# The down projection of a SwiGLU block as 2x2 block products of seven over 14 of its 22 inner chunks

### What does this kernel compute?

```python
def swiglu(h, w_gate, w_up, w_down):        # D_MODEL 1024, D_FF 2816 = 22 x 128
    return (jax.nn.silu(h @ w_gate) * (h @ w_up)) @ w_down

h = modulate(rms_norm(x, ffn1_norm_g[l]), sh1, sc1)
x = x + 0.5 * g1[:, None, :] * swiglu(h, ffn1_w_gate[l], ffn1_w_up[l], ffn1_w_down[l])
...
h = modulate(rms_norm(x, ffn2_norm_g[l]), sh3, sc3)
x = x + 0.5 * g3[:, None, :] * swiglu(h, ffn2_w_gate[l], ffn2_w_up[l], ffn2_w_down[l])
```

### Which lines change?

A pass's down projection (all but the very last pass of the program) works on pairs of output blocks, four pairs (`dp`), by the two token tiles. Of the 22 inner chunks the first 14 are taken as seven pairs, even and odd; for them seven products of seven matmuls each stand in place of eight, with sums of weights made by GpSimd (`dsum`, four operations of 128x896 bf16 for each pair of output blocks) and sums of activations made by VectorE (`dt1`, `dt2`, once a pass). The other 8 chunks are multiplied plainly onto the same PSUM banks (`rest`), four times 8 matmuls for a pair. Two ScalarE copies and two VectorE additions for each pair carry partial results between banks. The down weights are now one block of 14 chunks and one of 8 for each output block. The next pass's first weight sums stand earlier in the order, and the loads for the modulation vectors stand only in the gate and up part.

```diff
-GF = 11
+NPL = 14
+NPR = 7
+    if what in ("dsum", "da", "d2", "d6", "dp", "dc", "dd", "de"):
+        _, p, pr, dp = ix[0]
+        return [("wd", p, pr, i // 2, 2 * dp + i % 2, 0) for i in {"dsum": (0, 1), "da": (0,), "d2": (0,), "d6": (), "dp": (2, 3), "dc": (1, 2),
+                                                                    "dd": (1, 3), "de": (3,)}[what]]
...
+        for dp in range(KP):
+            if dp > 0:
+                yield "da", v(dp)
+                yield "d2", v(dp)
+                yield from some(djobs, 1)
+                yield "d6", v(dp)
+                yield "dp", v(dp), nn, NPL, NFC
...
+            yield "dc", v(dp), nn
...
+            if dp + 1 < KP:
+                yield "dsum", v(dp + 1)
+            elif after:
+                yield "wsum", (after[0], after[1], 0)
+            yield "dd", v(dp), nn
...
+            yield "de", v(dp), nn
...
+    def rest(self, name, v, i, ti, j0, j1):
...
+        pe.wait_ge(*k.on("w", "wd", p, pr, 1, 2 * dp + i, 0))
...
+        for j in range(j0, j1):
+            x = self.onto(k.bank(name, v), w[:, j - NPL, :], k.abuf(j, ti), j == NFC - 1)
...
+    def da(self, v):
+        pe, k = self.pe, self.k
+        _, p, pr, dp = v
+        pe.wait_ge(*k.on("w", "wd", p, pr, 0, 2 * dp, 0))
...
+        self.seven(k.bank("e", v), k.wdq(v, 0, 0), lambda i: k.abuf(2 * i, 0), True).then_inc(*self.tile("e1", v))
+        pe.wait_ge(*k.on("ds1", v))
+        self.room("f", v)
+        self.seven(k.bank("f", v), k.dsum(0), lambda i: k.abuf(2 * i, 1), True).then_inc(*self.tile("f5", v))
...
+    def d6(self, v):
...
+        pe.wait_ge(*k.on("seed", v))
+        pe.wait_ge(*k.on("ds2", v))
...
+    def dc(self, v, nn):
...
+        pe.wait_ge(*k.on("fadd", v))
...
+        self.seven(k.bank("k", v), k.wdq(v, 1, 0), lambda i: k.tmat(pr, 1, i), False).then_inc(*self.tile("k7", v))
+        pe.wait_ge(*k.on("ds4", v))
+        self.seven(k.bank("f", v), k.dsum(2), lambda i: k.abuf(2 * i + 1, 1), False).then_inc(
+            *k.inc("pe_tile", ("mm", "f3", v), ("free", "w", "wd", p, pr, 0, 2 * dp, 0)))
+        self.rest("f", v, 0, 1, NPL, NFC).then_inc(*k.inc("pe_tile", ("mm", "c12", v), ("free", "w", "wd", p, pr, 1, 2 * dp, 0)))
...
+    def dsum(self, v):
+
+        pool, k = self.pool, self.k
+        _, p, pr, dp = v
+        for i in range(2):
+            pool.wait_ge(*k.on("w", "wd", p, pr, 0, 2 * dp + i, 0))
+        if dp == 0:
+            pool.wait_ge(*k.on("mm", "f3", (p, pr, NFC - 2)))
+        else:
+            pool.wait_ge(*k.on("mm", "f3", ("d", p, pr, dp - 1)))
+        a11, a12, a21, a22 = k.wdq(v, 0, 0), k.wdq(v, 0, 1), k.wdq(v, 1, 0), k.wdq(v, 1, 1)
+        s1, s2, s4 = (k.dsum(i) for i in range(3))
+        pool.tensor_tensor(out=s1, in0=a21, in1=a22, op=ALU.add).then_inc(*k.inc("pool_ds", ("ds1", v)))
+        pool.wait_ge(*k.on("ds1", v))
+        pool.tensor_tensor(out=a21, in0=a11, in1=a21, op=ALU.subtract)
+        pool.tensor_tensor(out=s2, in0=s1, in1=a11, op=ALU.subtract).then_inc(*k.inc("pool_ds", ("ds2", v)))
+        pool.wait_ge(*k.on("ds2", v))
+        pool.tensor_tensor(out=s4, in0=a12, in1=s2, op=ALU.subtract).then_inc(*k.inc("pool_ds", ("ds4", v)))
...
```

More of the change, by code:

```diff
@@ L191 @@
 oSQ = oS
-assert oA >= oHS + 12288 + 3072 and oWS[2] + 3072 <= oS and oWS[1] + 3072 <= T_RS
+assert oA >= oHS + 12288 + 3072 and oWS[2] + 6 * NPR * 128 <= oS and oWS[1] + 3072 <= T_RS
 VP = 2080
@@ L303, in hsums, with wd, wdq, dsum @@
         return self.sb(oHS + i * KP * 1024, BF16, KP * TW, (KP, TW))
-    def wd(self, p, pr, g, dc, again):
-        return self.sb(self.w("wd", p, pr, g, dc, again), BF16, GF * 128, (GF, 128))
+    def wd(self, p, pr, g, dc, again=0):
+        n = (NPL, NFC - NPL)[g]
+        return self.sb(self.w("wd", p, pr, g, dc, again), BF16, n * 128, (n, 128))
+    def wdq(self, v, i, h):
+        _, p, pr, dp = v
+        return self.sb(self.w("wd", p, pr, 0, 2 * dp + i, 0) + h * NPR * 256, BF16, NPR * 128)
+    def dsum(self, i):
+        return self.sb(oWS[2] + i * NPR * 256, BF16, NPR * 128)
+    def apair(self, i, n, odd, ti):
+        return strided(self.sb(oA + (2 * (2 * i + odd) + ti) * 1024, BF16, (n - 1) * 2048 + TW), 0, [[2048, n], [1, TW]])
+    def tsum(self, pr, m, i, n=1):
+        if m < 2 and i == 5 or (m, i) == (0, 6):
+            at = oWS[1] + ((0, i - 5), (1, 2))[m][1] * 1024
+            return strided(self.sb(at, BF16, n * TW), 0, [[TW, n], [1, TW]])
+        if (m, i) in ((1, 4), (1, 6)):
+            at = oWS[0] + (i // 6) * 1024
+        else:
+            dc, ti = {0: lambda: (2 * i, 0) if i < 4 else (0, 1),
+                      1: lambda: (2 * i + 2, 1) if i < 3 else (1, 0),
+                      2: lambda: (2 * i + 3, 0) if i < 3 else (2 * i - 5, 1)}[m]()
+            at = oH + (dc * T + (2 * pr + ti) * TW) * 2
+        return strided(self.sb(at, BF16, (n - 1) * 2 * T + TW), 0, [[2 * T, n], [1, TW]])
+    def tmat(self, pr, m, i):
+        v = self.tsum(pr, m, i)
+        return strided(v, 0, [[1, TW]])
     def wmod(self, i):
@@ L445, with pass_above @@
 kS, kC, kF = 0, 1, 2
+def pass_above(p, pr):
+    b, l, f = p
+    if pr == 1:
+        return p, 0
+    if f == 1 or (b, l) == (0, 0):
+        return None
+    return ((b, 0, 1) if l == 1 else (b - 1, 1, 1)), 1
 def weights_of(step):
@@ L553, in walk @@
                 yield from ffn_walk(p, 1, n[2], n[3], [[]] * 4 + norm_jobs(n[3], 0, 1) + sq_jobs(new, 0) + sq_jobs(new, 1),
[L554 removed]
+                                    norm_jobs(new, 0, 1), none, (), ((b + 1, 0, 0), 0, new))
             else:
[L556 removed]
+                yield from ffn_walk(p, 1, n[2], n[3], [], norm_jobs(n[3], 0, 1), none, (), None, True)
     assert not mods, mods
@@ L583, in norm_jobs, with ffn_walk @@
     return jobs
-def ffn_walk(p, pr, n, nn, jobs, djobs, mod, at, dat, after, last=False):
+def ffn_walk(p, pr, n, nn, jobs, djobs, mod, at, after, last=False):
     jobs, djobs = list(jobs), list(djobs)
@@ L595, in q, with v @@
         return p, pr, fc
+    def v(dp):
+        return "d", p, pr, dp
     after_last = 0 if after else 1
@@ L602, in down, with done @@
             t = 2 * pr + ti
[L603 to L618, removed]
+            if ti == 0:
+                yield "sq", nn, t, dc
+                if dc > 0:
+                    yield "sa", nn, t, dc
+            elif dc > 4:
+                for d in range(3 * dc - 15, min(3 * dc - 12, DC)):
+                    yield "sq", nn, t, d
+                    if d > 0:
+                        yield "sa", nn, t, d
+    def done(dc, ti):
+        yield "sq", nn, 2 * pr + ti, dc
+        if ti == 1 and 0 < dc < DC - after_last:
+            yield "sa", nn, 2 * pr, dc
+        if ti == 0 and dc > 1:
+            yield "sa", nn, 2 * pr + 1, dc - 1
     for fc in range(NFC):
@@ L624, in ffn_walk @@
             yield "fc", q(fc - 1)
+        if fc + 1 == NFC and not last:
+            yield "dsum", v(0)
         if fc + 1 < NFC and (fc > 0 or (p, pr) == ((0, 0, 0), 0)):
@@ L632, in ffn_walk @@
             yield from mod()
-    assert not jobs
+        if not last:
+            if fc % 2 == 1 and 3 <= fc <= 2 * NPR + 1:
+                yield "dt1", p, pr, fc // 2 - 1
+            if fc + 2 == NFC:
+                yield "dt2", p, pr, 0
+            if fc + 1 == NFC:
+                yield "dt2", p, pr, 1
+    assert not jobs
+    if not last:
+        yield "da", v(0)
+        yield "fc", q(NFC - 1)
+        yield "d2", v(0)
+        yield "fd", q(NFC - 1)
+        yield "dt2", p, pr, 2
+        yield "dp", v(0), nn, NPL, NPL + 4
+        yield "d6", v(0)
+        yield "dp", v(0), nn, NPL + 4, NFC
+        yield from done(0, 0)
+        yield "dt2", p, pr, 3
+        for dp in range(KP):
[5 more added lines that the diff above has]
+                yield "dp", v(dp), nn, NPL, NFC
+                yield from done(2 * dp, 0)
+                yield from some(djobs, 2)
+            yield "dc", v(dp), nn
+            yield from done(2 * dp, 1)
+            if dp == 0:
+                yield from some(djobs, 1)
+            if dp + 1 < KP:
[3 more added lines that the diff above has]
+            yield "dd", v(dp), nn
+            yield from done(2 * dp + 1, 0)
+            if dp + 1 < KP:
+                yield from some(djobs, 2)
+            elif after:
+                yield "fa", (after[0], after[1], 0)
+                yield "wsum", (after[0], after[1], 1)
+            else:
+                yield "sa", nn, 2 * pr, DC - 1
+            yield "de", v(dp), nn
+            yield from done(2 * dp + 1, 1)
+            if dp < 2:
+                yield from some(djobs, 2)
+            if dp == 2:
+                yield from some(djobs, len(djobs))
+                if after:
+                    yield "hs", after[0], after[2], after[1]
+        if not after:
+            yield "d3", p[:2]
+            yield "st", nn, 2 * pr
+        yield "sa", nn, 2 * pr + 1, DC - 1
+        return
     yield from down(0, 0, 0, 10)
```

(192 more changed lines are left out.)

42 lines of the change are left out of this document (25 added, 17 removed).

### What did one profiled run look like?

How to read it: one execution, slowest core, us unless ns; L and a number is a source line. 1 busy time by engine, 2 the same in 40 slices (tenths; PEclk the granted TensorE clock), 3 DMA queues, 4 the chain that set the end, 5 groups by cost and what they waited for, 6 DMA issues and landing times.

```text
span 5588.2 us, 87900 instructions; the slowest of 8 cores (5577.5 to 5588.2 us)
## 1 busy us (share of the span) xinstructions
PE 5381.8 (96%) x26549; PEld 2474.6 (44%) x27066; DVE 3485.1 (62%) x6220; ACT 2193.8 (39%) x3499; POOL 680.1 (12%) x1082
## 2 busy tenths in 40 slices
PE   5999999999999999999999999999999999999998
PEld 2444444444444444444444444444444444444443
DVE  5565657755656565675675656677556555667665
ACT  4333433433333343343443334344333333434433
POOL 0111301010110130000000012000000002100000
PEclk8999999999999999999999999999999999999999
DMA  7654434355554443544664441234445444133456
GB/s 153 106 97 100 79 66 90 79 102 88 90 101 81 101 73 67 106 72 83 131 145 80 81 94 34 55 80 73 83 80 85 82 79 90 31 59 76 80 89 129
DMA packets 167056, 484.74 MB, mean 87 GB/s; under 512 B 16592, under 2 KB 16848, under 8 KB 166608
## 3 DMA queue, kind: packets, MB, share of 16 engines
q0 software_dynamic: 131040, 410.12, 42.4%
q1 hardware_dynamic: 35568, 68.99, 3.7%
HBM read 847.16 MB, written 33.55 MB: 158 GB/s over the span
## 4 chain that ended last, share of the span: by engine, by line
PE 89%; DVE 4%; issue 3%; DMA 1%; ACT 1%; SPq 0%; DVEq 0%; another core or an unknown queue 0%; ACTq 0%; POOL 0%; POOLq 0%
PE ps L943 33%; PE ps L1017 21%; PE ps L1190 6%; PE ps L963 5%; PE ps L955 5%; PE ps L1049 4%; PE ps L1264 3%; PE ps L1063 3%; PE ps L1121 2%; PE ps L1208 2%; PE ps L1200 1%; PE ps L1083 1%; DMA arena<-wmodt 1%; PE ps L1036 1%; DVE arena L1822 1%
## 5 line engine op out<-in xcount | busy, mean ns | idle before, releaser
L943 PE MATMUL ps<-arena 128*128 128x512 bf16 x8792 | 2036.7, 379 | 33.6 <-DVE ps L1679 16.3
L943 PEld LDWEIGHTS ps<-arena 128*128 128x128 bf16 x8960 | 875.1, 98 | 1091.7 <-issue 43.8
L1017 PE MATMUL ps<-arena 128*128 128x512 bf16 x5517 | 1223.9, 379 | 8.9 <-DMA arena<-wd 2.5
L1017 PEld LDWEIGHTS ps<-arena 128*128 128x128 bf16 x5632 | 550.1, 98 | 665.4 <-issue 5.3
L1343 ACT ACTIVATE arena<-arena 128x512 f32<-128x512 f32 x448 | 279.7, 627 | 931.2 <-DVE arena L1589 618.7
L1708 DVE SCALAR_TENSOR_TENSOR arena<-ps,arena 128x512 f32<-128x512 f32 x256 | 192.2, 751 | 620.9 <-PE ps L1017 611.8
L1685 DVE TENSOR_TENSOR ps<-ps,arena 128x512 f32<-128x512 f32 x352 | 246.2, 699 | 475.5 <-PE ps L943 467.0
L1467 ACT ACTIVATE arena<-ps,arena 128x512 f32<-128x512 f32 x384 | 253.7, 686 | 521.3 <-PE ps L943 518.5
L2049 POOL DMA_DIRECT2D arena<-wgu x352 | 186.1, 530 | 2098.0 <-PE ps L943 1727.4
L1370 ACT ACTIVATE ps<-ps 128x512 f32<-128x512 f32 x352 | 204.9, 582 | 570.5 <-PE ps L955 536.5
L1190 PE MATMUL ps<-arena 128*128 128x512 bf16 x1642 | 404.8, 380 | 1.1
(11 more groups left out here) (141 smaller groups left out, 5601.5 us busy)
## 6 DMA issues: line engine op xcount, KB each, us to landing
arena<-wgu POOLq DMA_DIRECT2D x352, 512.0 KB, 6.1
arena<-wd POOLq DMA_DIRECT2D x262, 352.0 KB, 5.0
arena<-wmodt POOLq DMA_DIRECT2D x80, 512.0 KB, 6.5
arena<-wmg POOLq DMA_DIRECT2D x64, 384.0 KB, 6.0
arena<-xT SPq DMA_DIRECT2D x64, 256.0 KB, 13.1
xs<-arena SPq DMA_DIRECT2D x16, 1024.0 KB, 4.5
arena<-xs SPq DMA_DIRECT2D x16, 1024.0 KB, 18.7
outT<-arena SPq DMA_DIRECT2D x16, 1024.0 KB, 8.0
```

The source lines that it names most:

```text
L943: return self.pe.matmul(out, lhsT=lhsT, rhs=rhs, start=False, stop=last, skip_group_check=True)
L1017: x = pe.matmul(ps, lhsT=k.wd(p, pr, g, dc, again)[:, j % GF, :], rhs=k.abuf(j, ti), start=j == 0, stop=j == NFC - 1)
```

### How long did it take before?

| what | value |
|---|---|
| times of three runs, us | 5592.21, 5853.81 (median), 6099.47 |
| the profiled execution's own time, us | 5589.75 |
| its span on the slowest core, us | 5588.2 |
| TensorE matmuls, busy us (share), count | 5381.8 (96%), 26549 |
| VectorE, busy us (share) | 3485.1 (62%) |
| ScalarE, busy us (share) | 2193.8 (39%) |
| GpSimd, busy us (share) | 680.1 (12%) |
| share of TensorE in the chain that ended last | 89% |
| of it the down projection's line L1017 | 21% |

### Did it help?

The edit cost 7.2% of the run time.

The changed kernel is slower: it takes 5990 to 5994 us where the kernel before takes 5592 to 5594 us, a ratio of 1.072 (95% interval 1.070 to 1.073). Some executions of both kernels take longer, with a lower granted clock on the cores of one die, which is why the median given for before lies higher; they are left out of the ratio and of all that follows. The profiled execution took 5994.01 us, against 5589.75 before.

The account below looks back on a forecast made before the run. TensorE was taken to bound the kernel where the change acts, with waits on a GpSimd load-and-sum chain added: 5590 - 92 - 12 + 243 + 15 = 5744 us. Predicted 5740 us, range 5560 to 5900.

Parts of the forecast that it names:

- Matmuls removed: Down projection: 81 matmuls replace 88 per pair of output blocks, 420 fewer at 0.219 us, 92 us less.
- The step that failed: Handovers between pairs: a 23.1 us load-and-sum chain against 17.7 us of matmuls, 5.4 us waiting 45 times, 243 us.
- GpSimd's four sums: Between the 448 KB landing and the last eight chunks' loads: 2.0 us per sum, 8.0 us for four.
- VectorE's activation sums where gate/up ends: End of gate/up: VectorE's sums may cost 1 us a pass, 15 us in all.
- The earlier weight sums of the next pass: Next pass's sums come sooner, returning 12 of the 18.0 us that TensorE waits for L1668.

### Why was the prediction wrong?

It forecast 5740 us, slower by 2.6%; measured were 5992 us, slower by 7.2% and outside its range. The main cause of the measured loss: the ScalarE copy that the new form puts into TensorE's path comes late 45 times, at each handover from one pair of output blocks to the next, 313 us of waiting in all, and the half clock, most of it after these waits, costs another 107 us. With the copy ahead in ScalarE's order, the norm work moved away from the handovers, the loads of the last eight chunks ahead of GpSimd's sums of weights, and these sums made by VectorE instead, the kernel took 5630 us instead of 5994.

- Matmuls removed, 92 us less. The count holds (420), and TensorE does not wait inside a pair for anything else of size. One of them takes 0.215 us, not 0.219: the stretch of 10.74 us from which that was read has 50 weight loads and lacks one matmul record, so the term is 90 us. Nothing of it is seen in the time, since even in the best order measured 83 us of new waits and 25 us more of slow clock stand against it.
- The step that failed: the wait at each handover was put down to the load of the last eight chunks, issued behind GpSimd's four sums, at 5.4 us and 243 us in all. With these loads issued ahead of the sums and nothing else changed, the kernel took 5988 us, no better. TensorE waited 7.0 us each time for ScalarE's copy (L1571) instead, 6.6 us with the loads ahead.
- That step was not empty. GpSimd's sums took 1.9 to 2.4 us each (2.0 was assumed), the loads 5.1 and 3.9 us (5.6 and 4.3 assumed). When only the norm work was moved away from the sums, the load appeared as a wait of 117 us; the moved norm work alone gave 17 us, the early loads alone 6, both 166. A real limit of nearly the same length stood behind the first, and undoing either alone showed almost nothing.
- The forecast had no term for ScalarE. Before the change, nothing in the down projection waited for ScalarE or VectorE but the freeing of banks (TensorE idled 8.9 us in all before its matmuls, L1017), so their queues, with the norm work of other tiles in them, could run late for free. The copy stands in ScalarE's queue behind squares and norm activations that wait for VectorE, and only seven matmuls (1.5 us) cover it. With the early loads and the sums on VectorE, so that GpSimd holds nothing up, the copy was still 4.1 us late each time (5774 us); with the copies ahead and the norm work moved, the sums still on GpSimd, the wait for it was gone (5729 us). With the sums on VectorE the order alone was worth 144 us (5774 to 5630). So the order in the queue is a cause by itself.
- GpSimd's sums were costed only by their own duration. They also hold VectorE up: its norm operations took 239 us more in all. Moving the sums to VectorE, with the early loads, gave 214 us (5988 to 5774), and 99 us with the copies ahead (5729 to 5630), of which the runs do not separate the hold from the shorter sums. The Trainium skill, page "SBUF — State Buffer", section "SBUF: two separate sides", says that VectorE and GpSimd share a port pair which one instruction locks for its whole length, and that a VectorE operation with two SBUF inputs takes part in this against a GpSimd operation that reads SBUF. The trace agrees: two such operations took 4.65 us beside GpSimd's (0.75 us each alone), and the residual addition with one input in PSUM kept its 0.74 us.
- The clock had no term either. After a wait of 6.7 us the next 11 matmuls ran at a granted clock of 0.50, 2.1 us more; in the whole kernel this came to 107 us more than before the change (120 against 13), a third on top of the waits.
- VectorE's activation sums where gate/up ends were taken at 15 us. TensorE waited 38 us there for VectorE's L1879, 2.5 us a pass, since GpSimd's first four sums fall into the same stretch: with the sums on VectorE this wait was 0.2 us in all.
- The earlier weight sums of the next pass were to give 12 us and gave about 8: the 18.0 us of waits for the sum of weights (L1668 before) are gone, but before the same product (L963 before, L1047 now) TensorE now idles 12.4 us in place of 20.5, nearly all of it for L1887, a gate product.

### What carries over to other kernels?

When a change puts an operation of a second engine between two matmuls, cost it from where it stands in that engine's queue, with all that waits ahead of it, not from its own duration: here 0.58 us of copy cost 7.0 us. Work given to GpSimd cost VectorE time here, where both read two operands from SBUF; read VectorE's mean durations, not only its busy share. And when undoing one suspect gives nothing, undo it together with the next: two limits of like length hide each other (6 and 17 us alone, 166 together).

### What was not expected of the hardware?

The hold was total and not a sharing: while GpSimd's two-input operations of 1.9 to 2.4 us ran, VectorE's two-SBUF-input operations lasted up to 2.39 us where they take 0.68 or 0.75 alone. In the trace of the changed kernel 178 norm operations (L1799 and L1780) started at least 0.2 us before the end of one of GpSimd's sums; every one of them ended 0.55 us behind that sum, and none earlier. The 52 residual additions (L1910, one input in PSUM) that started so all ended before the sum, after 0.74 to 0.75 us.

Behind each of the 45 idle times of 4.6 to 8.0 us in the changed kernel TensorE ran some ten matmuls (8 to 13) at half clock, 0.427 us from one to the next in place of 0.215. With the early loads and the sums on VectorE, where it idled 3.2 to 5.4 us, this was so behind 34 of 45, and 75 us were lost in the whole kernel. With the copies ahead as well it was so behind none of the 30 waits for the copy (1.3 to 1.6 us), and 38 us were lost.
